# Prompt attention in 64x64 products: scores by query halves, and the turns of two pieces together into two banks

## The diff under test

Scores: each product has 64 queries stationary in place of 128, so that four products (two query halves f, two groups g) stand for two. Turns: each 128x128 block is turned by four ordinary 64x64 products with a part of the identity in place of one `transpose`; query half e goes to bank 4+e. A group of up to two pieces is turned as one event, waits at its start for the scaling of both pieces and for both copies of the group before; ACT then copies bank 4 and DVE bank 5. Where the first of two pieces to be read is the last of its unit, the second is read behind the turn. Three slots of two pieces replace five of one. The values have the same products, and read their moving operand in two stretches of 64.

```diff
-AT_RING, AT_LEAD, AT_GROUP, AT_SLOTS = 6912, 4, 4, 5
+AT_RING, AT_LEAD, AT_GROUP, AT_SLOTS = 6912, 4, 4, 3
...
-        self.events, queue, waiting = [], [], []
+        self.events, self.groups, self.group_of, queue, waiting = [], [], {}, [], []
...
         now = queue[:AT_GROUP + (len(queue) > 8)]
         for a in range(0, max(len(waiting), len(now)), 2):
-            self.events += [("V", pc) for pc in waiting[a:a + 2]] + [("T", pc) for pc in now[a:a + 2]]
+            read, turned = [("V", pc) for pc in waiting[a:a + 2]], now[a:a + 2]
+            late = len(read) == 2 and waiting[a] in self.last_piece
+            self.events += read[:1] if late else read
+            if turned:
+                self.events.append(("T", len(self.groups)))
+                self.group_of.update((pc, len(self.groups)) for pc in turned)
+                self.groups.append(turned)
+            self.events += read[1:] if late else []
         return queue[len(now):], now, ready
 
     def by_need(self, n):
...
-        pt = sb("probsT", [P, NPT, 512])
+        pt = sb("probsT", [P, NPT, 2, 512])
...
+        def key_halves(br):
+            return (NCMP,) if br == 0 else (HD, HD)
+
+        def copied(u, e):
+            pieces = [plan.pieces[pc] for pc in plan.groups[u]]
+            m = NCMP if all(piece[0][1] == 0 for piece in pieces) else P
+            w = 256 * (len(pieces) - 1) + 2 * HD * len(pieces[-1])
+            return pt[0:m, u % NPT, e, 0:w], k.ps[0:m, 4 + e, 0:w]
+
+        def read_before(eng, u):
+            if u >= NPT:
+                eng.wait_ge(pvd, plan.groups[u - NPT][-1] + 1)
 
         @block.sync
         def _(sp):
...
-                    for g in range(2):
-                        last = nc.tensor.matmul(k.ps[:, 2 * (s % 2) + g, at:at + w], k.qT[half(g), j, i * P:(i + 1) * P],
-                                                keys[half(g), t0:t0 + w], start=True, stop=True)
+                    for f in range(2):
+                        for g in range(2):
+                            last = nc.tensor.matmul(k.ps[half(f), 2 * (s % 2) + g, at:at + w],
+                                                    k.qT[half(g), j, i * P + f * HD:i * P + (f + 1) * HD],
+                                                    keys[half(g), t0:t0 + w], start=True, stop=True)
                     at += w
                 last.then_inc(scored, 1)
 
-            def turn(pc):
-                n = plan.pieces[pc][0][0]
-                pe.wait_ge(scaled, 6 * n + max(2 * (3, 1, 2)[br] for _, br, t in plan.pieces[pc]))
-                if pc >= 2:
-                    pe.wait_ge(pt_v if pc % 2 else pt_a, (pc - 2) // 2 + 1)
-                for b, (n, br, t) in enumerate(plan.pieces[pc]):
-                    m = NCMP if br == 0 else P
-                    for g in range(2):
-                        last = nc.tensor.transpose(k.ps[0:m, 4 + pc % 2, (2 * b + g) * P:(2 * b + g + 1) * P],
-                                                   region(n, br, g, t * P, m), k.ident[:])
+            def turn(u):
+                for pc in plan.groups[u]:
+                    n = plan.pieces[pc][0][0]
+                    pe.wait_ge(scaled, 6 * n + max(2 * (3, 1, 2)[br] for _, br, t in plan.pieces[pc]))
+                if u:
+                    pe.wait_ge(pt_a, u)
+                    pe.wait_ge(pt_v, u)
+                for r, pc in enumerate(plan.groups[u]):
+                    for b, (n, br, t) in enumerate(plan.pieces[pc]):
+                        for g in range(2):
+                            at = r * 256 + (2 * b + g) * HD
+                            for f, m in enumerate(key_halves(br)):
+                                for e in range(2):
+                                    last = nc.tensor.matmul(k.ps[f * HD:f * HD + m, 4 + e, at:at + HD],
+                                                            region(n, br, g, t * P + f * HD, m)[half(e)], k.ident[half(e), half(e)],
+                                                            start=True, stop=True)
                 last.then_inc(pt_ps, 1)
 
             def values(pc):
-                n = plan.pieces[pc][0][0]
+                n, u = plan.pieces[pc][0][0], plan.group_of[pc]
+                r = plan.groups[u].index(pc)
                 if pc == plan.first_of[n] and n >= 2:
                     pe.wait_ge(gatedo, n - 1)
-                pe.wait_ge(pt_v if pc % 2 else pt_a, pc // 2 + 1)
+                pe.wait_ge(pt_a, u + 1)
+                pe.wait_ge(pt_v, u + 1)
                 for b, (n, br, t) in enumerate(plan.pieces[pc]):
-                    m = NCMP if br == 0 else P
                     for g in range(2):
-                        at = (1 + 2 * br) * P + g * HD
+                        m, at, lo = NCMP if br == 0 else P, (1 + 2 * br) * P + g * HD, r * 256 + (2 * b + g) * HD
                         vals = k.vc[:, half(g)] if br == 0 else k.kvtok[:, plan.first_tile(n, br) + t, at:at + HD]
-                        last = nc.tensor.matmul(k.ps[half(g), 6 + n % 2, 0:P], vals,
-                                                pt[0:m, pc % NPT, (2 * b + g) * P:(2 * b + g + 1) * P],
-                                                start=(br == 1 and t == 0), stop=(br == 0))
+                        last = nc.tensor.matmul(k.ps[half(g), 6 + n % 2, 0:P].rearrange("p (e q) -> p e q", e=2), vals,
+                                                pt[0:m, u % NPT, :, lo:lo + HD], start=(br == 1 and t == 0), stop=(br == 0))
                 last.then_inc(pvd, 1)
...
-
-        def copied(pc):
-            m = NCMP if plan.pieces[pc][0][1] == 0 else P
-            w = 2 * P * len(plan.pieces[pc])
-            return pt[0:m, pc % NPT, 0:w], k.ps[0:m, 4 + pc % 2, 0:w]
 
         @block.scalar
         def _(act):
...
-                elif kind == "T" and u % 2 == 0:
-                    to, src = copied(u)
+                elif kind == "T":
+                    to, src = copied(u, 0)
                     act.wait_ge(pt_ps, u + 1)
-                    if u >= NPT:
-                        act.wait_ge(pvd, u - NPT + 1)
+                    read_before(act, u)
                     nc.scalar.activation(to, src, ACT.Copy).then_inc(pt_a, 1)
                 elif kind == "R":
                     for s in held:
...
-                elif kind == "T" and u % 2 == 1:
-                    to, src = copied(u)
+                elif kind == "T":
+                    to, src = copied(u, 1)
                     dve.wait_ge(pt_ps, u + 1)
-                    if u >= NPT:
-                        dve.wait_ge(pvd, u - NPT + 1)
+                    read_before(dve, u)
                     nc.vector.tensor_copy(to, src).then_inc(pt_v, 1)
```

More of the change, by code:

```diff
@@ L2137, in __init__ @@
             first = min(s for s, parts in enumerate(self.steps) for part in parts if part[0] == n and part[1] == br)
-            assert m is None or where["T", self.last_piece[m]] < where["S", first], (n, br, g, m)
+            assert m is None or where["T", self.group_of[self.last_piece[m]]] < where["S", first], (n, br, g, m)
     def turns(self, s, queue, waiting, ready):
@@ L2348, in mask @@
                         elif plan.freed[n, br, g] is not None:
-                            dve.wait_ge(pt_ps, plan.last_piece[plan.freed[n, br, g]] + 1)
+                            dve.wait_ge(pt_ps, plan.group_of[plan.last_piece[plan.freed[n, br, g]]] + 1)
                         to = neg_m if final else first_m
```

## What the kernel has to compute

```python
s_c = jnp.einsum('btgjd,bcgd->btgjc', qg, kc).astype(f32) - slopes[None, None, :, :, None] * c_dist[None, :, None, None, :]
p_c = masked_softmax(s_c, c_mask[None, :, None, None, :])
o_c = jnp.einsum('btgjc,bcgd->btgjd', p_c, vc)
```

## Baseline

| what | value |
|---|---|
| time, median of 3 runs | 1705.83 us (1698.94 to 1709.0) |
| profiled execution: its own time, its span | 1709.87 us, 1707.8 us |
| PE busy, whole span | 1625.1 us (95%) |
| PE busy, 760 to 800 us | 39.08 of 40 us, granted clock 1.00 |
| DVE, ACT, POOL busy, 760 to 800 us | 28.94, 25.53, 23.06 us |
| in the stage: values (L2284) on PE | 70.1 us 128*64, and 13.1 us 63*64 |
| turns (L2270) on PE | 57.9 + 18.7 + 10.6 + 1.5 us |
| scores (L2257) on PE, 64x512, 128, 63, 384, 256 | 46.7 + 11.2 + 11.2 + 10.8 + 7.3 us |
| one score record 64*128, 64x384 | 10.8 us in 48 records |
| elsewhere (L1232): 64*64, 64x344 | 213.6 us in 2304 records |
| PE idle in the stage for DVE's copy of turns | 3.5 us, 12 times |

### Its profile

How to read it: one execution, slowest core, us unless ns; L and a number is a source line. 1 busy time by engine, 2 the same in 40 slices (tenths; PEclk the granted TensorE clock), 3 DMA queues, 4 the chain that set the end, 5 groups by cost and what they waited for, 6 DMA issues and landing times. The chain is left out here.

```text
span 1707.8 us, 45233 instructions
## 1 busy us (share of the span) xinstructions
PE 1625.1 (95%) x19863; PEld 1163.6 (68%) x19863; DVE 874.4 (51%) x1780; ACT 576.3 (34%) x1239; POOL 411.4 (24%) x455
## 2 busy tenths in 40 slices
PE   7999999999999998999997989899999999999997
PEld 5788777777776555676666879665678888445443
DVE  3433555556654376777766644361141465634434
ACT  5221444444542113667663211213222211101344
POOL 0212322233331161556454210123100022100110
PEclk9999999999999999999999989899999999999999
DMA  5112010000101305802003975558601220700001
GB/s 165 37 50 56 4 28 17 16 17 16 29 16 35 93 23 117 229 40 100 1 2 106 319 221 175 170 126 190 149 21 50 80 103 16 272 0 1 25 25 50
DMA packets 116872, 136.15 MB, mean 80 GB/s; under 512 B 48620, under 2 KB 99509, under 8 KB 111726
## 3 DMA queue, kind: packets, MB, share of 16 engines
q1 hardware_dynamic: 107426, 83.97, 17.3%
q0 software_dynamic: 9216, 49.29, 9.6%
q10 hardware_dynamic: 36, 0.01, 0.0%
HBM read 120.64 MB, written 16.62 MB: 80 GB/s over the span
## 5 line engine op out<-in xcount | busy, mean ns | idle before, releaser
L1232 PE MATMUL ps<-xnT,rw_side_w 64*64 64x344 f32 x2304 | 213.6, 455 | 3.7 <-ACT zT L1557 1.9
L2672 PE MATMUL ps<-xnT,zT 128*128 128x344 f32 x384 | 121.5, 466 | 0.0
L1232 PEld LDWEIGHTS ps<-xnT,rw_side_w 64*64 64x64 f32 x2304 | 96.1, 133 | 34.6 <-issue 11.7
L2405 POOL TENSOR_SCALAR probs<-probs,row_sums,gates 128x63 f32<-128x63 f32 (+6 forms) x148 | 95.1, 658 | 100.9 <-DVE row_sums L2361 100.3
L2672 PEld LDWEIGHTS ps<-xnT,zT 128*128 128x128 f32 x384 | 72.0, 195 | 36.4 <-issue 6.3
L2310 ACT ACTIVATE probs<-probs,neg_max 128x63 f32<-128x63 f32 (+6 forms) x148 | 87.5, 595 | 1.6 <-DVE neg_max L2351 1.6
L2257 PE MATMUL ps<-kT,zT 64*128 64x512 f32 (+3 forms) x384 | 74.1, 498 | 2.3 <-PEq L82 1.4
L3379 POOL TENSOR_TENSOR mT<-mT,gate_n 128x258 f32<-128x258 f32 x28 | 23.7, 854 | 216.3 <-DVE gate_n L3342 216.3
L2284 PE MATMUL ps<-probsT,kvtok 128*64 128x128 f32 x1056 | 75.3, 280 | 0.0
L2326 ACT ACTIVATE probsT<-ps 128x512 f32<-128x512 f32 (+1 forms) x80 | 45.8, 573 | 82.3 <-PE ps L2270 82.3
L2270 PE MATMUL ps<-ident,probs 128*128 128x128 f32 (+1 forms) x460 | 68.1, 279 | 4.7 <-DVE probsT L2382 3.1
(11 more groups left out here) (623 smaller groups left out, 3613.7 us busy)
## 6 DMA issues: line engine op xcount, KB each, us to landing
w_z<-in_w_in_dram SPq DMA_DIRECT2D x13, 512.0 KB, 5.2
xnT_kept<-xnT SPq DMA_DIRECT2D x1, 4128.0 KB
x_tok<-in_x_prompt_dram SPq DMA_DIRECT2D x8, 512.0 KB
rw_side_w<-in_w_in_dram SPq DMA_DIRECT2D x16, 256.0 KB, 3.5
zT<-in_w_in_dram SPq DMA_DIRECT2D x8, 512.0 KB, 5.0
ring_k<-in_w_in_dram SPq DMA_DIRECT2D x8, 512.0 KB, 5.2
w_out<-in_w_out_dram SPq DMA_DIRECT2D x1, 4096.0 KB
h_tok<-in_x_prompt_dram SPq DMA_DIRECT2D x8, 512.0 KB, 8.6
```

The lines of the kernel that those rows point to most:

```text
L1232: last = nc.tensor.matmul(k.ps[half(f), bank, 0:CG], w.side[half(e), g // 3 % 2, c, half(f)], k.xnT[half(e), c, third(g)], start=(phase == ...
L2405: nc.gpsimd.tensor_scalar(every, every, ls[:, at:at + 1], k.gates[:, i, gate:gate + 1], ALU.mult, ALU.mult).then_inc(scaled, 1)
L2672: ins = self.nc.tensor.matmul(self.k.ps[:, self.banks[n % nb], 0:CG], self.w[:, t % 2, c, :], self.k.xnT[:, c, g * CG:(g + 1) * CG], start ...
```

## A guess before measuring

The prediction took PE to bound the stage. Scores -6, turns +3 and waits +8 us, with values unchanged, summed to +5 us and 1711 us, range 1693 to 1726 us.

## Timing with the edit

Slower: a run takes 0.97% more time than it did.

The changed kernel took 1719.54 us (median of 5 runs, 1716.16 to 1729.39) beside 1706.52 us for the kernel before (5 runs, 1698.94 to 1709.57): ratio 1.0097, 95% interval 1.0052 to 1.0143, slower by 13 us. The profiled execution took 1729.39 us, its span is 1727.6 us, 19.8 us over that of before.

A forecast was written before the change was run, and what follows sets the result against it.

The forecast's parts named there:

- the sum: Whole kernel: scores -6, turns +3 and waits +8 us, values unchanged, make +5 us, so 1711 us.
- PE bounds the stage: In the stage: PE busy 39.08 of 40 us at granted clock 1.00; only its stream's length or new waits move the end.
- New waits: At groups' turns: the whole group waits for both copies, half a group earlier; about 40 at 0.1 to 0.3 us, some 8 us.
- Turns as small products: Block turns: 64 records replace 8, 0.96 us plus about 0.1 us; over some 66 groups 0 to 6 us lost, middle 3.
- Scores: Score products in the stage: twice the products with smaller loads, about 8% less on 87 us, about 6 us gained.
- The way to the other side: In the stage: gaps between forms shrink 0.1 us on some 200 bursts, waits stay at 3.5 us; about 1685 us.

## Afterwards

### Why the prediction held, and where its steps missed

The forecast was 1711 us with a range of 1693 to 1726 us and the highest chance on no change within 0.5%. The kernel took 1719.54 us, 13 us over before (ratio 1.0097, interval 1.0052 to 1.0143): inside the range, but 8 us above its middle, and slower by more than 0.5%, an outcome that had the chance of 0.38 and not the highest, 0.42. In the second set of runs it took 1726.12 us, at the very end of the range. That it held is owed to the width of the range: the terms for the scores, the turns and the DMA traffic all erred the same way, and the stage grew by 19.8 us where the sum had 5.

The main cause of the outcome is that PE, which bounds this stage, stands still more while its busy time does not grow (1624.5 us in place of 1625.1 us): it waits for both copies at the start of each group of turns, and it pauses within bursts of small products. In the traces the stage grew from 251.2 to 271.0 us, and PE's idle time in it from 15.6 to 38.3 us. Of these 19.8 us the new schedule alone costs 8.3 us: with the old 128-wide products put back under it, the stage took 259.5 us. The rest, 11.5 us net, comes with the small products, and most of it falls where DMA traffic meets them. The stage has four like quarters, one for each head pair. The quarter in which POOL gathers the sample's chunks by DMA took 67.4 us and fell to 62.0 us when the gathers were moved out of it, while with the old products under the same traffic it took 62.15 us. A quarter without traffic, called quiet here, took 62.55 us, and 59.5 us before.

- **PE bounds the stage, so only its stream or new waits move the end.** Right. Before, PE is busy 58.1 of 59.5 us in a quarter; over the stage PE's idle time grew by 22.7 us and its busy time fell by 2.9 us, which makes the 19.8 us.
- **New waits, 8 us.** Right in mechanism and in the sum, with luck in its factors. A group's turn now waits as a whole for the copies of both banks; the schedule alone made the stage 8.3 us longer. Letting each piece wait for its own bank again brought it to 253.5 us, so 6.0 us of them are the joint wait; with the joint wait kept and the values put back ahead of the turn it took 257.4 us. But the sum came from about 40 waits of 0.1 to 0.3 us, and the traces show fewer and longer ones: with the schedule alone, PE waited 21 times for DVE's copy, 15.3 us together, and 14 times before, 5.2 us.
- **Turns as small products, 3 us lost.** The record time was right: eight blocks as 64 records hold PE 0.95 us where 8 transposes held it 1.02 us, 15 ns a record. "TensorEngine Tiling (Array Packing)" in the Trainium skill, section Instruction Overhead, says that a product with one moving column is as long as one with some 60; the trace agrees, as bursts of 32 records with 2 and with 64 columns lasted 0.64 and 0.67 us. The term was mis-sized because it counted only what PE does. In the quiet quarter the small products, put under the same schedule, take PE's busy time from 57.77 to 56.64 us and its idle time from 3.9 to 5.9 us, 0.9 us lost net, although 64-wide scores alone, in the kernel before, gain 0.6 us there. By an estimate from these two runs the turns cost about 1.5 us a quarter, 6 us in the stage, as waits.
- **What the sum lacked: the cost of the small products under DMA traffic.** This is the step that failed most. The change brings 8,946 more records (54,179 against 45,233), nearly all on PE in this one stage, and the two quarters with traffic take 3.5 and 4.9 us more than the quiet one, 8.4 us. Most of it is pauses in mid-burst for no semaphore, up to 1.75 us long. They cost twice: behind those of the gathers the granted clock was 0.62 for 4.5 us, for the most part at 1.2 GHz, and two bursts took 1.65 us more. With the old products under the same traffic there was no such pause, and the clock stayed at 1.00. The Trainium skill, "Runtime: NRT & Kernel Launch", section Instruction fetch mechanics, says that a sequencer streams its instructions through a DMA queue of its own in blocks of 16 KiB, and calls the cost of going from one block to the next mostly hidden. The block size agrees with the page of the profile (3.16 MB in 193 packets are 16.4 KB each), and the kernel before has no pause in this stage that would speak against a hidden cost. Whether the pauses with the small products are that cost no row shows.
- **Scores, 6 us gained.** By the stage the size was wrong. PE's busy time did fall, by 1.2 us a quarter or 4.8 us in the stage, but with the scores alone changed the stage got only 0.7 us shorter; the kernel took 1699.9 us beside 1705.41 us (ratio 0.9972, 0.9939 to 1.0005), which shows no gain and rules out none up to 10 us. Turns then wait for copies and scalings that come no sooner: PE's idle time rose from 1.4 to 2.0 us a quarter.
- **The way to the other side, shorter gaps between forms and no new waits.** It did not come: two full score steps went from 1.92 to 1.87 us and the waits rose.

Open: the turns' 6 us are worked out from two runs and taken to add up, and were not run alone. Nor was the stage run with all DMA traffic out of it. What makes the pauses is not settled: putting the old products back took away the instructions, the 64x64 form of the turns and the values' reading in two stretches all at once, and in two traces of the change the quarters with traffic took the same to 0.3 us, where a wait for instructions was expected to vary. The stage lengths are of single traces; the traced execution of the schedule alone was 9 us shorter than the median of its kernel, so its 8.3 us are the less certain.

### What to carry to other kernels

Where two engines empty the banks that a third fills, a wait for both at the start of a large group costs the slack of half a group, even if no copy is longer: let each bank's next write wait for its own copy. Cost a split of products not by its busy time alone but by its instructions, and look at what DMA does in those microseconds, and at the granted clock behind every pause. When one kernel's runs differ by more than the change, compare the stage from trace to trace; here the whole times laid 14.3 of 20.7 us on the schedule, and the stage 8.3 of 19.8 us.

### What the runs showed of the hardware

- A burst of PE work can pause for no semaphore when small products are dense and DMA is busy: 0.2 to 0.4 us each around 804 to 809 us, up to 1.75 us elsewhere. They fall in the values too, whose products are as before but for reading their moving operand in two stretches. Shorter ones, 0.19 to 0.55 us, came with DMA nearly idle. None was seen in the stage in the five traces with 128-wide turns.
- Behind such pauses the granted clock falls: PE was busy 2.6 of 5.0 us at a granted clock of 1.00, then the clock was 0.62 for 4.5 us, and 16 records of 64x512 took 3.23 us in place of 1.87 us.
- From the first convolution product of the next stage to the end, work that only the moved gathers touched took 765.1 to 796.9 us in eight traces (765.1 with the gathers moved to its start, 778.1 before, 781.4 and 782.9 with the change, 770.2 with the old products). A good part of the difference lies in one wait of PE in the chunk convolutions: 8.4 us before, 8.9 us with the change again and 18.75 us with the values ahead of the turn, which is 10.4 of the 18.8 us between the first and the last; the two shortest have no wait over 4 us there. Why it varies is not settled; it is larger than most terms of the sum.
